# Rope's block swap by transfers, and a new order of the differential groups

## What was changed

In groups 1 to 7 ScalarE makes one plain copy of the projection into `osq` (the buffer of the head norm's squares, free at that time), and four transfers on SP's queue put its 32-row blocks crosswise into `qsw`. GpSimd waits for the transfers. Group 0 keeps the four ScalarE copies. All tables of layer 0 are set anew.

```diff
-    DIFF: dict(S=[5, 5, 11, 21, 23, 35, 36, 49, 60, 61], T=[23, 37, 60, 73, 84], PVS=[64], PVP=[92], VT=7, SS=114),
+    DIFF: dict(S=[5, 5, 14, 23, 23, 33, 36, 47, 60, 61], T=[24, 37, 59, 73, 83], PVS=[61], PVP=[95], VT=3, SS=116),
 ACT_AT
-    DIFF: dict(EXP=[8, 10, 15, 22, 27, 36, 49, 53, 63, 67], P=[22, 40, 58, 82, 84], V=12, OS=[67], OSH=[], O=[104],
-               SCALE=117, OH=123, W=[30, 82, 89], SWAP=[39, 70], KH=54, KH2=-1, QH=86),
+    DIFF: dict(EXP=[8, 10, 15, 22, 24, 36, 49, 51, 63, 67], P=[22, 43, 59, 81, 82], V=11, OS=[67], OSH=[], O=[94],
+               SCALE=118, OH=125, W=[30, 74, 96], SWAP=[31, 65], KH=66, KH2=-1, QH=91),
 DVE_AT
-    DIFF: dict(MAX=[9, 11, 20, 20, 24, 30, 43, 54, 55, 65], W=[-1, 12, -1, 29, -1, 36, -1, 60, -1, 81], P=[33, 46, 78, 83,
-               84], OS=[99], OSL=[], OL=[], NORM=121, SPLIT=126, K=33, RK=54, KL=82, Q=74, RQ=85, QL=96, AUG=-1,
-               V=100),
+    DIFF: dict(MAX=[9, 11, 20, 20, 22, 42, 43, 47, 56, 65], W=[-1, 19, -1, 26, -1, 42, -1, 73, -1, 80], P=[34, 46, 70, 82,
+               93], OS=[102], OSL=[], OL=[], NORM=119, SPLIT=123, K=34, RK=50, KL=74, Q=57, RQ=93, QL=97,
+               AUG=-1, V=94),
 POOL_AT
-    DIFF: dict(OSQ=91, VL=0, SIN=[9, 15], W=[6, 47, 57]),
+    DIFF: dict(OSQ=82, VL=0, SIN=[25, 51], W=[17, 51, 93]),
 ACT_ONE
-    DIFF: dict(W=[10, 32, 94], SWAP=[15, 22], KH=56, KH2=-1, QH=44, F=-1, N=17),
+    DIFF: dict(W=[0, 41, 89], SWAP=[12, 21], KH=86, KH2=-1, QH=46, F=-1, N=15),
 DVE_ONE
-    DIFF: dict(K=20, RK=71, KL=87, Q=20, RQ=29, QL=85, AUG=-1, V=38, F1=-1, F2=-1),
+    DIFF: dict(K=21, RK=69, KL=104, Q=12, RQ=25, QL=96, AUG=-1, V=31, F1=-1, F2=-1),
 POOL_ONE
-    DIFF: dict(SIN=[13, 25], W=[0, 37, 53]),
+    DIFF: dict(SIN=[20, 41], W=[11, 26, 81]),
-LAST_TICKS = {DIFF: 127, FOX: 102}
+LAST_TICKS = {DIFF: 126, FOX: 102}
...
+            def swap_halves(g, which):
+                sp.wait_ge(ps_swapped, val(g * 2 + (which + 1)))
+                for q in range(4):
+                    o = q ^ 1
+                    sp.dma_start(qsw[32 * q:32 * q + 32, :], osq[32 * o:32 * o + 32, :]).then_inc(swap_loaded, 16)
...
             def group(L, g, first=False, second=False):       # SP
                 if not start:
                     load_unit(u)
                 if not first:
+                    if L == DIFF and not second:
+                        swap_halves(g - 1, 1)
...
                 load_unit(u + 2)
+                if L == DIFF and not first:
+                    swap_halves(g, 0)
...
             def swap(g, n, which, quadrants):                 # ScalarE, groups 1 to 7
                     if which:
+                        act.wait_ge(swap_loaded, val((g * 2 - 1) * 64))
                         act.wait_ge(rope_done[0], val(g + 1))
...
+                    nc.scalar.activation(halves(osq[:]), src, ACT.Copy).then_inc(ps_swapped, 1)
+                    return
...
             def times_sin(g, which):                          # GpSimd
-                pool.wait_ge(ps_swapped, val(g * 2 + (which + 1)))
+                if first(g):
+                    pool.wait_ge(ps_swapped, which + 1)
+                else:
+                    pool.wait_ge(swap_loaded, val((g * 2 + (which - 1)) * 64))
```

More of the change, by code:

```diff
@@ L309, in encoder @@
         ps_swapped = sem("ps_swapped")
+        swap_loaded = sem("swap_loaded")
         xh_done = sem("xh_done")
@@ L494, in _ @@
                     if n == 0:
+                        if L == DIFF:
+                            swap_halves(Num(7), 1)
                         store_v(L, Num(6))
@@ L874, in swap @@
             def swap(g, n, which, quadrants):
+                src, dst = proj(n.c % 2), swapped_half(g, which)
                 if first(g):
@@ L885, in swap @@
                             act.wait_ge(rope_done[0], 1)
-                src, dst = proj(n.c % 2), swapped_half(g, which)
+                        else:
+                            act.wait_ge(oss_done, val(g - 1))
+                    nc.scalar.activation(halves(osq[:]), src, ACT.Copy).then_inc(ps_swapped, 1)
+                    return
                 for q in quadrants:
```

## The program it belongs to

```python
def _rope(x, pos):                       # half = 32, heads of 64 rows in the kernel's layout
    x1, x2 = xf[..., :half], xf[..., half:]
    return jnp.concatenate([x1 * cos - x2 * sin, x2 * cos + x1 * sin], axis=-1)

def _diff_mixer(h, ...):                 # h: normed x
    q, k, v = split(h @ w_qkv)           # q and k through _rope
    p = softmax(q @ k.T / 8, chunk mask) # two maps a head
    a = p[:, :, 0] - lam * p[:, :, 1]
    o = rmsnorm(a @ v, subln_w) * (1 - lam_init)
    return o @ w_o, k, v
```

## The kernel as it stood

| | before |
|---|---|
| median of three runs | 1514.61 us |
| profiled execution | 1505.47 us (span 1503.2) |
| PE busy | 1470.1 us (98%) |
| ACT, DVE, POOL busy | 637.1, 603.9, 713.7 us |
| chain that ended last | PE 94% |
| 288 KB store of K, layer 0 | 2.1 us from issue to landing |

### One profiled run, no edit

The page is one execution under the profiler, slowest core; times in us unless marked ns, Lnnn a source line. Parts: engine busy times, 40 slices in busy tenths (PEclk is TensorE's granted clock), DMA queues, the critical chain, the costliest instruction groups (busy, mean ns, idle before and its releaser), DMA issues.

```text
span 1503.2 us, 30285 instructions
## 1 busy us (share of the span) xinstructions
PE 1470.1 (98%) x10911; PEld 1448.5 (96%) x10911; DVE 603.9 (40%) x1122; ACT 637.1 (42%) x1106; POOL 713.7 (47%) x870
## 2 busy tenths in 40 slices
PE   6999999999999999999989999999999999999996
PEld 6999999999999999999989999999999999999996
DVE  7677676451111111111468788774411111111112
ACT  6677777352222222222356666663422222222111
POOL 4544554455555555545532323333555555554442
PEclk9999999999999999999999999999999999999998
DMA  4322222122222222222222222212222222222222
GB/s 174 105 70 86 68 85 77 64 78 84 84 84 84 84 84 81 80 89 77 98 77 81 66 78 65 90 59 71 71 84 84 84 84 81 75 78 92 78 88 76
DMA packets 41558, 123.78 MB, mean 82 GB/s; under 512 B 4624, under 2 KB 9232, under 8 KB 41504
## 3 DMA queue, kind: packets, MB, share of 16 engines
q1 hardware_dynamic: 41504, 123.06, 24.8%
HBM read 111.21 MB, written 11.83 MB: 82 GB/s over the span
## 4 chain that ended last, share of the span: by engine, by line
PE 94%; DVE 2%; POOL 1%; issue 1%; ACT 1%; DMA 0%; SPq 0%; DVEq 0%; ACTq 0%
PE ps L523 80%; PE ops L647 3%; PE sps L584 3%; PE tps L604 2%; PE ops L637 1%; POOL w_lo L1172 1%; PE sps L586 1%; PE sps L590 1%; PE sps L592 1%; DVE acc L1291 1%; PE tps L618 0%; DVE xT L1300 0%; PE ops L654 0%; PE sps L712 0%; DMA xT<-x_in 0%
## 5 line engine op out<-in xcount | busy, mean ns | idle before, releaser
L1172 POOL TENSOR_TENSOR w_lo<-w_raw,w_hi 128x256 fp32r<-128x256 f32 x780 | 582.1, 777 | 692.9 <-ACT w_hi L837 690.7
L523 PE MATMUL ps<-xh,w_hi 128*128 128x288 f32 x2160 | 476.2, 302 | 17.0 <-DVE xl L1575 8.0
L523 PE MATMUL ps<-xh,w_lo 128*128 128x288 f32 x2160 | 461.9, 296 | 0.0
L523 PE MATMUL ps<-xl,w_hi 128*128 128x288 f32 x2160 | 461.2, 295 | 0.0
L837 ACT ACTIVATE w_hi<-w_raw 128x1024 fp32r<-128x1024 f32 (+1 forms) x200 | 208.7, 1044 | 407.0 <-PE ps L523 404.2
L523 PEld LDWEIGHTS ps<-xh,w_hi 128*128 128x128 f32 x2160 | 344.6, 190 | 20.5 <-issue 19.2
L523 PEld LDWEIGHTS ps<-xh,w_lo 128*128 128x128 f32 x2160 | 347.9, 189 | 0.0
L523 PEld LDWEIGHTS ps<-xl,w_hi 128*128 128x128 f32 x2160 | 347.7, 189 | 0.0
L523 PE MATMUL ps<-hl,w_hi 128*128 128x288 f32 x704 | 151.1, 295 | 0.0
L523 PE MATMUL ps<-hh,w_hi 128*128 128x288 f32 x704 | 151.1, 295 | 0.0
L523 PE MATMUL ps<-hh,w_lo 128*128 128x288 f32 x704 | 150.9, 295 | 0.0
(11 more groups left out here) (186 smaller groups left out, 1763.9 us busy)
## 6 DMA issues: line engine op xcount, KB each, us to landing
w_raw<-w_units SPq DMA_DIRECT2D x184, 512.0 KB, 3.2
w_raw<-w_units SPq DMA_DIRECT2D x16, 384.0 KB, 3.0
xT<-x_in SPq DMA_DIRECT2D x8, 288.0 KB, 5.6
dk_out<-kf SPq DMA_DIRECT2D x8, 288.0 KB, 2.1
dv_out<-vf SPq DMA_DIRECT2D x8, 288.0 KB, 4.1
fk_out<-kf SPq DMA_DIRECT2D x8, 288.0 KB, 4.1
fv_out<-vf SPq DMA_DIRECT2D x8, 288.0 KB, 4.2
y_out<-yt SPq DMA_DIRECT2D x8, 288.0 KB, 2.3
```

The costliest lines, as they stand in the source:

```text
L523: mm = nc.tensor.matmul(out[:, half, :], w[:, k, :], rhs[:, kt, half * HALF:(half + 1) * HALF], start=start and w is w_hi[slot] and rhs is ...
L1172: part = nc.gpsimd.tensor_tensor(w_lo[slot][:, k:k + 2, :], w_raw[slot][:, k:k + 2, :], w_hi[slot][:, k:k + 2, :].bitcast(F32), ALU.subtract)
```

## Expected

TensorE was taken to bound the differential groups; the opening's loss of about 3.5 us and roughly 1 us at half clock were summed as 4.0 us slower, giving 1518.6 us, range 1513.5 to 1522.5.

## Timing with the edit

New time over old: 1.0086, so slower.

| | before | changed |
|---|---|---|
| median of four runs | 1514.66 us | 1527.49 us |
| lowest to highest | 1511.51 to 1515.4 | 1526.28 to 1527.72 |
| profiled execution | 1505.47 us (span 1503.2) | 1527.47 us (span 1525.2) |
| first product of the output projection of layer 0 starts | 249.61 us | 263.46 us |

The changed kernel is slower: ratio 1.0086, interval 1.0070 to 1.0102, that is 12.8 us. The time lies above the predicted range.

A forecast was written before the change was run, and what follows sets the result against it.

The forecast's parts named there:

- That TensorE bounds the groups and a lighter ScalarE buys nothing by itself: Differential groups: TensorE busy 30.60 of 30.60 us, ScalarE 22.65, so freeing ScalarE buys nothing there by itself.
- The step that failed: Later groups' swap: one copy of about 0.7 us and four transfers at 2 us equal four copies of 2.62 us.
- So no wait is removed and probably none is added.: Later groups: equal swap time and a slightly earlier copy start leave TensorE's waits as they were.
- its slack of 0.58 us: Later groups: GpSimd's low half of the next K weights ends at 157.13 us, 0.58 us before TensorE needs it.
- The opening: Before group 1: K about 0.9 us sooner, Q's sine product 4.3 us later, scores near 42 us, net loss about 3.5 us.
- now ordered after that rotation: Opening: V's evacuation is put behind Q's rotation by the new order, so it hangs behind the late sine product.
- 1 us of slow clock: After the opening's gaps: roughly another 1 us lost at half clock.
- the stated 4.0: Whole kernel: the sum of the predicted effects, 4.0 us slower.
- One more switch between projection and attention in each group: Later groups: the added switches cost some tenths of a microsecond in all.
- The rival given for "not slower": Opening: V's evacuation and the key's halves not held behind the late product; only the earlier K unit remains, about 1513 us.

## Review

### Why the prediction was wrong

The main cause: the four 32-row transfers that put a projection's blocks crosswise (one swap) need 4.02 us from the end of ScalarE's copy to GpSimd's sine product, and the chain behind them (sine product 1.4 us, low half of the next K weights 3.3 us on GpSimd) then ends after TensorE has run out of work, at the seven boundaries between groups (the last one to the output projection). Shown by leaving two of the four transfers out, which brought the data 1.29 us sooner: the waits at the boundaries went, the time fell from 1527.49 to 1519.42 us, and the start of the output projection went from 263.46 to 254.35 us, 9.1 of the 13.85 us that the stage had lost.

- That TensorE bounds the groups and a lighter ScalarE buys nothing by itself: right as far as seen. ScalarE's busy time fell by 30 us and the time rose. With two transfers left out, so that TensorE waits at no boundary, a group takes 30.8 us from one group's 512-column score product to the next group's; before it took 30.6, with ScalarE's full load.
- The step that failed: "One copy of about 0.7 us and four transfers, which I put at 2 us (288 KB stores land in 2.1), take the same time" as four copies of 2.62 us. "So no wait is removed and probably none is added." The mechanism was named, with its slack of 0.58 us; the term was mis-sized. The copy took 0.65 us, but 2.1 us is the time of one 72 KB transfer alone, from its issue to its landing. SP issues the four one after another, 0.53 to 0.59 us each, 2.43 us in all, so that 4.67 us passed from the start of the copy to the sine product. Before, with four copies, it was 2.70 us. The swap thus became 1.97 us longer, against 0.58 us by which GpSimd's weights were early and 0.26 us by which the copy starts earlier: 8.14 us ahead of the K unit before, now 8.40 us ahead of 133.64 us. That is where the unit would have followed, 0.10 us behind the start of the product before it, as it does with two transfers left out. The unit started at 134.94 us, 1.30 us late. The 0.58 us was not all slack, as TensorE started 0.34 us after the weights were ready (134.60 us). By the same reading the seven units were 1.06 to 1.31 us late, 8.3 us in all; the rest of the 9.1 us lies inside the groups, 0.15 us in each.
- The opening, where the prediction put nearly its whole loss, by moving GpSimd's low weights ahead of the sine product of Q: right in kind, near in sum, and that in part by luck. The sine product ended at 34.32 us (predicted 35.3, 31.02 before), since the weights took 2.80 us and not 3.83; the K unit came 1.85 us sooner, predicted 0.9. V's transposes and the first scores did wait, 1.76 and 2.06 us; the scores started at 39.45 us (predicted 42, 37.89 before). V's evacuation is not "now ordered after that rotation": it stood behind Q's rotation before too (31.05 and 32.25 us). With only the opening's order put back, the output projection started 3.06 us sooner; predicted 3.5 us and 1 us of slow clock, which make the stated 4.0 only if that 1 us counts half. Against that run the scores started just 0.79 us later. The work from them to the first 512-column score product took 5.36 us, with a granted clock of 0.50 (1.2 GHz) up to 44.5 us, in place of 2.87 us at 1.00: the wait was smaller than predicted and the slow clock dearer. The timed runs give 1.8 us, within their scatter.
- One more switch between projection and attention in each group: predicted at some tenths of a microsecond in all. With the boundary waits away a group is 0.2 us longer than before, about 1.4 us over seven. TensorE does make one more switch in each group, but that the 0.2 us come from it is read from the spacing and was not tried alone.
- 9.1 (transfers), 3.06 (opening) and 1.4 us (longer groups) make 13.6 of the 13.85 us. So the way that the time moved was forecast from the smaller part; two thirds of the loss came from the place that the prediction put at nothing.
- The rival given for "not slower" (V and the keys not held behind the late product) didn't happen: both waited.
- What the prediction didn't see at all: the new order of the engines' work and the transfers lean on each other. The new order with the old copies took 1554.1 us, the transfers in the old order 1542.69 us, both together 1527.49 us. Each part alone was worse than the whole.

Open: what the change would cost if transfers were free. With no transfers at all, GpSimd's sine product fell beside VectorE's scaling of the probabilities and the kernel took 1533.54 us, so other waits took their place.

The Trainium skill, DMA: Bandwidth & Descriptors (Issuing engines are not separate DMA queues), says that issuing from several engines saves only the sequencer's time to start a transfer, "which is usually small relative to the DMA itself". The trace differs in size here: four issues are 2.43 us, and one transfer lands 2.1 us after its issue begins. That the time is saved agrees: with two of the four issues on ScalarE's queue the sine product came 3.09 us behind the copy in place of 4.02. But ScalarE stood 1.74 us for it, and the kernel took 1563.78 us.

### What to carry to other kernels

Several small transfers on one queue cost here the issues in series up to the last one, plus that one's time from issue to landing (4.02 us for four, 2.73 for two). Price both, from the end of what they wait for to the start of what waits for them, and hold the sum against the slack at the next piece of work of the engine that bounds. An engine freed off the critical path paid nothing here, while the latency put in its place can reach the engine that bounds. In a kernel whose engines follow fixed orders, look at every engine's order again when one duration changes: this order worked with a copy of 0.65 us and cost 1554.1 us with copies of 2.61 us.

### What the runs showed of the hardware that was not expected

An issue of a 32-row transfer within SBUF took 0.53 to 0.59 us on SP (100 to 136 us), one of a 128-row weight load 0.33 us; with two of them on ScalarE's queue, ScalarE's next instruction came 1.74 us behind its copy.

VectorE's scaling of 128x256 by a column took 0.35 us alone. With no transfers made, it took 1.58 us where GpSimd's 128x576 product started with it at 157.25 us; it ended 0.14 us after the product. The Trainium skill, SBUF — State Buffer (Who interferes with whom), says that such an operation can run in a mode that takes a port pair shared with GpSimd, that whichever issues first holds the pair for its whole instruction, and that the other "fully blocks". The row fits that, as VectorE ended only after GpSimd; the mode is not in the trace.

The first products of layer 0's feed-forward, unchanged, took 276.1 us in the profiled execution of before and 282.9 us in that of the changed kernel and of each of the other six runs. From 500 to 550 us before and the changed kernel had no wait and a granted clock of 1.00, with 292 against 296 ns for a product. What makes the difference is not shown.
